# Eight-core hybrid encoder: the normed residual is transposed by transposing transfers instead of TensorE

**Profile.** One profiled execution on the slowest core, in us unless ns is written; L12 is line 12 of the kernel. 1 busy time (PEld: TensorE's weight loads), 2 busy tenths in 40 slices (PEclk: granted clock), 3 DMA queues, 4 the chain that ended last, 5 costly groups with the idle time before them and its releaser, 6 DMA issues.

```text
span 3160.8 us, 48516 instructions; the slowest of 8 cores (3143.3 to 3160.8 us)
## 1 busy us (share of the span) xinstructions
PE 2943.4 (93%) x15154; PEld 1379.3 (44%) x15154; DVE 1689.5 (53%) x3994; ACT 1052.8 (33%) x1744; POOL 774.7 (25%) x1378
## 2 busy tenths in 40 slices
PE   4679899979999999999999999999999999999996
PEld 2334444434444444444444444444444444444442
DVE  1344655463546656466455655466564664557436
ACT  3332332433332333324332343423333243322110
POOL 1332142413131141312231141411314122311001
PEclk8789999989999999999999999999999999999998
DMA  9348888965656566655665665664666556645642
GB/s 202 55 71 122 127 131 127 141 114 87 94 82 100 81 94 95 95 94 88 101 94 79 98 105 82 95 94 81 94 94 94 94 87 101 94 67 98 116 75 73
DMA packets 284369, 309.46 MB, mean 98 GB/s; under 512 B 12216, under 2 KB 275032, under 8 KB 284120
## 3 DMA queue, kind: packets, MB, share of 16 engines
q0 software_dynamic: 272512, 269.04, 57.7%
q1 hardware_dynamic: 11608, 37.31, 4.0%
HBM read 566.71 MB, written 8.65 MB: 182 GB/s over the span
## 4 chain that ended last, share of the span: by engine, by line
PE 75%; DVE 9%; issue 5%; DMA 5%; ACT 3%; POOL 1%; DVEq 0%; ACTq 0%; SPq 0%; POOLq 0%
PE PS L860 24%; PE PS L869 24%; PE PS L756 10%; PE PS L843 6%; PE PS L798 4%; PE PS L786 3%; DMA MR<-w_in 3%; DVE WS L1076 2%; DVE XF L1199 1%; PE PS L852 1%; DVE LST L1184 1%; DMA LNB<-ln_b 1%; DVE XF L1202 1%; PE PS L743 1%; ACT L913 1%
## 5 line engine op out<-in xcount | busy, mean ns | idle before, releaser
L869 PE MATMUL PS<-FR,H 128*128 128x512 bf16 x4096 | 929.6, 382 | 26.2 <-DVE XF L1221 20.9
L860 PE MATMUL PS<-XB,FR 128*128 128x512 bf16 x4096 | 919.4, 380 | 8.8 <-DVE XF L1221 3.6
L869 PEld LDWEIGHTS PS<-FR,H 128*128 128x128 bf16 x4096 | 396.9, 98 | 500.0 <-issue 45.9
L860 PEld LDWEIGHTS PS<-XB,FR 128*128 128x128 bf16 x4096 | 393.5, 98 | 474.6 <-issue 23.8
L756 PE MATMUL PS<-XB,MR 128*128 128x512 bf16 x2048 | 500.3, 394 | 32.8 <-DMA MR<-w_in 29.6
L1208 DVE TENSOR_TENSOR H<-H 128x512 bf16<-128x512 bf16 x512 | 214.2, 425 | 566.9 <-ACT H L998 562.5
L998 ACT ACTIVATE H<-PS 128x512 bf16<-128x512 f32 x512 | 291.4, 596 | 391.3 <-PE PS L860 390.5
L1221 DVE TENSOR_TENSOR XF<-XF,PS 128x512 f32<-128x512 f32 x384 | 258.5, 685 | 228.3 <-PE PS L869 227.0
L756 PEld LDWEIGHTS PS<-XB,MR 128*128 128x128 bf16 x2048 | 203.6, 101 | 284.1 <-issue 71.7
L612 POOL TENSOR_SCALAR DG<-IDENTB,WCVT 128x128 bf16<-128x128 bf16 x512 | 319.1, 636 | 0.2 <-issue 0.2
L900 ACT ACTIVATE XH<-XF 128x1024 bf16<-128x1024 f32 x112 | 118.3, 1056 | 552.7 <-DVE XF L1202 552.5
(11 more groups left out here) (124 smaller groups left out, 2443.7 us busy)
## 6 DMA issues: line engine op xcount, KB each, us to landing
FR<-w_ff POOLq DMA_DIRECT2D x144, 1024.0 KB, 9.9
MR<-w_in POOLq DMA_DIRECT2D x80, 1024.0 KB, 10.0
MR<-w_out POOLq DMA_DIRECT2D x32, 1024.0 KB, 10.1
LNG<-ln_g SPq DMA_DIRECT2D x19, 512.0 KB, 7.1
LNB<-ln_b SPq DMA_DIRECT2D x19, 512.0 KB, 8.5
XF<-x SPq DMA_DIRECT2D x16, 512.0 KB, 14.9
y<-XF SPq DMA_DIRECT2D x16, 512.0 KB, 2.7
WP<-w_pool POOLq DMA_DIRECT2D x4, 128.0 KB, 7.7
```

The source lines that it names most:

```text
L860: ins = e.matmul(ps[:, :], lhsT=W[:, k, (j % 4) * 128:(j % 4 + 1) * 128], rhs=XB[:, k, tok], start=k == 0, stop=k == 7)
L869: ins = e.matmul(ps[:, :], lhsT=H[:, j, p:p + 128], rhs=W[:, j, :], start=j == 0, stop=j == 7)
```

**Timings so far.**

- median of 3 runs: 3171.53 us (3163.88 to 3600.11)
- the profiled execution's own time: 3161.88 us
- its span (slowest core): 3160.8 us
- PE busy: 2943.4 us, 93%
- DVE / ACT / POOL busy: 1689.5 / 1052.8 / 774.7 us
- mean bytes moved: 98 GB/s
- granted TensorE clock, cores: 0.973 to 0.98
- chain that ended last: PE 75%, DVE 9%, issue 5%, DMA 5%, ACT 3%

**Computes.**

```python
for l in range(DEPTH):
    mix = hybrid_mixer(x, w_in[l], b_gate[l], w_conv[l], hn_g[l], w_pool[l], pool_scale[l], w_out[l])
    x = layer_norm(ALPHA * x + mix, ln1_g[l], ln1_b[l])
    x = layer_norm(ALPHA * x + squared_relu_mlp(x, w_ff1[l], w_ff2[l]), ln2_g[l], ln2_b[l])
```

**Modification.** Steps `tr1` and `tr2` (after the first and second norm) leave TensorE and ScalarE and become one transposing transfer a token tile, issued from SP, from XH straight to XB. They no longer take a PSUM bank. The cast of the next tile to XH, and the matmuls that read XB, wait for the transfer's landing. Step `tr0` (the input, once) stays on TensorE. In the table of lengths the two steps become 0.1 us on SP and 4.5 us on a resource of their own (XBAR), so the merged order of all steps is another.

```diff
-N_BANKS = {"gt2": 2, "oo": 2, "dc": 2, "gt0": 0, "hn": 0, "cast0": 0, "lns1": 0, "lna1": 0, "lns2": 0, "lna2": 0}
+N_BANKS = {"gt2": 2, "oo": 2, "dc": 2, "gt0": 0, "hn": 0, "cast0": 0, "lns1": 0, "lna1": 0, "lns2": 0, "lna2": 0, "tr1": 0, "tr2": 0}
...
     if k in ("lna1", "lna2"):
-        tr = ("tr" + k[3], l, s, i - 1, "PE")
+        tr = ("tr" + k[3], l, s, i - 1, "XBAR")
...
-    if k in ("tr0", "tr1", "tr2"):
+    if k == "tr0":
         return [("ACT", 1.05, ["PE"], 1)]
+    if k in ("tr1", "tr2"):
+        return [("SP", 0.1, [("lna" + k[2], l, s, i, "ACT")], 0), ("XBAR", 4.5, ["SP"], 0)]
...
@@ sp_program @@
+                elif kind in ("tr1", "tr2"):
+                    w = int(kind[2])
+                    n = g * 4 + i
+                    t = s * 4 + i
+                    q.wait_ge(act_xh[w], n + 1)
+                    e.dma_start_transpose(out=XB[:, :, t * 128:(t + 1) * 128], in_=XH[w - 1][:, :]).then_inc(xb_landed[w], 16)
...
@@ pe_program @@
-                elif kind in ("tr0", "tr1", "tr2"):
+                elif kind == "tr0":
...
-                    q.wait_ge(act_xb[1], g * 4 + 4)
+                    q.wait_ge(xb_landed[1], 16 * (g * 4 + 4))
...
@@ act_program @@
                 elif kind in ("lna1", "lna2"):
-                        if n:
-                            pl, ps_ = divmod((n - 1) // 4, 4)
-                            done(q, "tr%d" % w, pl, ps_, (n - 1) % 4)
-                        elif w == 1:
+                        q.wait_ge(xb_landed[w], 16 * n)
+                        if w == 1:
                             done(q, "tr0", 0, 3, 3)
                         q.wait_ge(dve_ap[w], 2 * n + 2)
                         e.activation(out=XH[w - 1][:, :], in_=XF[:, s * 4 + i, :], func=AF.Identity).then_inc(act_xh[w], 1)
...
-                elif kind in ("tr0", "tr1", "tr2"):
-                    w = int(kind[2])
+                elif kind == "tr0":
                     t = s * 4 + i
                     ps = bank(banks[0])[:, :].bitcast(BF16).rearrange("p (k t) -> p k t", t=128)
```

More of the change, by code:

```diff
@@ L94, in mlp_stream @@
     return w
-N_BANKS = {"gt2": 2, "oo": 2, "dc": 2, "gt0": 0, "hn": 0, "cast0": 0, "lns1": 0, "lna1": 0, "lns2": 0, "lna2": 0}
+N_BANKS = {"gt2": 2, "oo": 2, "dc": 2, "gt0": 0, "hn": 0, "cast0": 0, "lns1": 0, "lna1": 0, "lns2": 0, "lna2": 0, "tr1": 0, "tr2": 0}
 U = 0.2139
 PE_US = {"gate": 8 * U, "o": 8 * U, "pool": 8 * U, "proj": 8 * U, "v": 8 * U, "outp": 8 * U, "f1": 8 * U, "f2": 8 * U, "conv": 4 * U,
-         "pmap": U, "gt1": 0.3, "gt2": 0.5, "gt3": 0.3, "ktr": 0.45, "s": 0.4, "oo": 1.1, "dc": 0.5, "ht": 0.45, "tr0": 0.9, "tr1": 0.9, "tr2": 0.9}
+         "pmap": U, "gt1": 0.3, "gt2": 0.5, "gt3": 0.3, "ktr": 0.45, "s": 0.4, "oo": 1.1, "dc": 0.5, "ht": 0.45, "tr0": 0.9}
 SEM = 0.12
@@ L165, in needs @@
     if k == "gate":
-        return [("tr2", l - 1, s, 3, "ACT") if l else ("tr0", 0, s, 3, "ACT")]
+        return [("tr2", l - 1, s, 3, "XBAR") if l else ("tr0", 0, s, 3, "ACT")]
     if k == "gt1":
@@ L188, in needs @@
         return [("cast0", l, s, i, "ACT")]
-    if k in ("tr1", "tr2"):
-        return [("lna" + k[2], l, s, i, "ACT")]
     if k == "f1":
-        return [("tr1", l, s, 3, "ACT")]
+        return [("tr1", l, s, 3, "XBAR")]
     if k == "f2":
@@ L231, in schedule @@
     pos = dict.fromkeys(streams, 0)
-    free = dict.fromkeys(("PE", "ACT", "DVE", "POOL", "SP", "DMA"), 0.0)
+    free = dict.fromkeys(("PE", "ACT", "DVE", "POOL", "SP", "DMA", "XBAR"), 0.0)
     bank_free = [0.0] * 8
@@ L504, in build @@
         act_xh = {w: sem(f"act_xh{w}") for w in (0, 1, 2)}
-        act_xb = {w: sem(f"act_xb{w}") for w in (0, 1, 2)}
+        act_xb = sem("act_xb")
+        xb_landed = {w: sem(f"xb_landed{w}") for w in (1, 2)}
         act_hr = sem("act_hr")
@@ L518, in xb_in @@
             if l == 0:
-                q.wait_ge(act_xb[0], s * 4 + 4)
+                q.wait_ge(act_xb, s * 4 + 4)
             else:
-                q.wait_ge(act_xb[2], ((l - 1) * 4 + s) * 4 + 4)
+                q.wait_ge(xb_landed[2], 16 * (((l - 1) * 4 + s) * 4 + 4))
         def done(q, kind, l, s, i):
@@ L844, in pe_program @@
                     ins.then_inc(full[banks[0][0]], 1)
-                elif kind in ("tr0", "tr1", "tr2"):
-                    w = int(kind[2])
+                elif kind == "tr0":
                     n = g * 4 + i
-                    ps = bank(banks[0], act_xb[w], n + 1)[:, :].bitcast(BF16).rearrange("p (k t) -> p k t", t=128)
-                    q.wait_ge(act_xh[w], n + 1)
-                    xh = XH[1 if w == 2 else 0]
+                    ps = bank(banks[0], act_xb, n + 1)[:, :].bitcast(BF16).rearrange("p (k t) -> p k t", t=128)
+                    q.wait_ge(act_xh[0], n + 1)
+                    xh = XH[0]
                     for k in range(8):
@@ L900, in act_program @@
                         e.activation(out=XH[w - 1][:, :], in_=XF[:, s * 4 + i, :], func=AF.Identity).then_inc(act_xh[w], 1)
-                elif kind in ("tr0", "tr1", "tr2"):
-                    w = int(kind[2])
+                elif kind == "tr0":
                     t = s * 4 + i
                     ps = bank(banks[0])[:, :].bitcast(BF16).rearrange("p (k t) -> p k t", t=128)
-                    e.activation(out=XB[:, :, t * 128:(t + 1) * 128], in_=ps, func=AF.Identity).then_inc(act_xb[w], 1)
+                    e.activation(out=XB[:, :, t * 128:(t + 1) * 128], in_=ps, func=AF.Identity).then_inc(act_xb, 1)
                 elif kind == "gate":
```

**Estimate beforehand.** TensorE was taken to bound the kernel, its matmuls filling 93% of the span. From 3171.5 us, 71.4 (transposes) and 21.7 (cast waits) came off and 27 (mixer's weights) went on: 3105 us, range 3050 to 3260.

**Outcome.** Run time went up by 3.5%.

The change made the kernel slower: 3.5% (ratio to the kernel before 1.0351, 95% interval 1.0316 to 1.0386).

A forecast was written before the change was run, and what follows sets the result against it.

The forecast's parts named there:

- TensorE saves 71.4 us: On TensorE: 112 of 128 token tiles' transposes leave, saving seven eighths of the transposing line's 81.6 us, 71.4 us.
- The wait for casts goes, 21.7 us: TensorE's idle time before the transposes, waiting for casts of the normed residual, goes too: 21.7 us saved.
- The mixer's weights wait 27 us more: TensorE's 29.6 us wait for the mixer's weight tiles nearly doubles, as transposes want the same DMA engines: plus 27 us.
- The later start of the first matmuls is covered by the other stream: On TensorE: the first MLP and gate matmuls start later, but the other stream of work covers it; no term in the sum.
- ScalarE waiting for landings: ScalarE's cast waits for the previous transpose; at 8 us each, MLP banks stall, about 3245 us; slower by over 2%: 0.31.

**Why the prediction was wrong.**

It forecast 3105 us, 2% faster. The kernel took 3.5% longer than before, 3275 to 3289 us, outside the range of 3050 to 3260 us. The main cause of the measured outcome lies in the new order of the steps: it reloads the layer norms' scale and shift rows at places with no room for the load. With the rows loaded once (later norms then use the first norm's rows), the changed kernel took 1.0087 times the time of the kernel before instead of 1.0351, while the kernel before gains only 0.0065 by the same edit; the difference is 2.0 of the 3.5 points, some 63 us. VectorE reaches the first tile of a norm before its rows have landed and waits 80.7 us in all (15.8 before). The evictions (copies that empty a PSUM bank) stand behind it in its queue, so TensorE lacks a free bank: its wait for VectorE's evictions of the MLP grew from 24.5 to 99.6 us.

The order does this without any transfer: the new order with the transposes left on TensorE took 1.0301 (95% interval 1.0278 to 1.0324). That does not clear the transfers. Put alone into the old order, they took 1.0351 as well (1.0253 to 1.0449), by other waits, so the losses of the two parts don't add, and taking back either one alone leaves a loss of 3.0 to 3.5%.

Point by point:

- **The step that failed: the order was left out of the sum.** The prediction read the change as 112 transposes moved, and its sum has no term for the new order, though the diff says that the order is made from the table of lengths. That table has no entry for the row loads. With 4.5 us for a transfer in it, the order lets a tile's norm start only when the tile before it has landed, the tiles of the two norms come to stand side by side in it, and the one pair of row buffers is reloaded with no room: 27 loads instead of 19. (Worked out by `schedule` alone, without a run, 0.9 to 3.0 us in that place of the table give 19 loads and 6.0 us give 31.) The number alone isn't it: with a rule that cut the loads to 17, VectorE still waited 47.4 us for them and the kernel took 1.0275. What the order costs was 3.0 points without any transfer, where the prediction has nothing.
- **TensorE saves 71.4 us: too much.** It was seven eighths of the 81.6 us that the transposing line is busy. Matmul records overlap (each lasts about 220 ns), and busy time by line counts the overlap with the neighbours. The starts tell more; the kernel before, TensorE:

```profile
1006.09 0.61 PE L852 MATMUL PS<-IDENTB,XH 128*128 128x128 bf16 x8
1006.53 8.80 PE L860 MATMUL PS<-XB,FR 128*128 128x512 bf16 x40
1015.25 0.61 PE L852 MATMUL PS<-IDENTB,XH 128*128 128x128 bf16 x8
1015.73 10.52 PE L860 MATMUL PS<-XB,FR 128*128 128x512 bf16 x48
```

  The next matmul starts 0.44 to 0.48 us after the first transpose of a tile, so 112 tiles are worth some 50 us (112 x 0.45). In the new order with the rows loaded once, TensorE's busy time differed by 34.0 us between transposes on TensorE and transfers. Why this is less than 50 us stays open.
- **The wait for casts goes, 21.7 us: right.** It is gone.
- **The mixer's weights wait 27 us more: too much.** 29.6 us became 37.4, and a tile of weights landed after 10.9 us instead of 10.0. With the transposes put back on TensorE in the same order, it was 26.4 us and 10.0 us, so the transfers crowd the weights by some 11 us of waiting.
- **The later start of the first matmuls is covered by the other stream: right for TensorE's own wait.** It waited 1.3 us in all for a transpose to land.
- **ScalarE waiting for landings was named as the way to slower, and is real, but not the largest part.** ScalarE waits 84.7 us for landings; TensorE's wait for ScalarE's evictions of the MLP grew from about 2 to 34.5 us. The prediction set it at 1.5 us a tile beyond the gain, if a transfer took nearer 8 us, and came to 3245 us (with 1.5 us for each of 112 tiles added to the time after the saving, 3171.5 - 93.1 + 168 = 3246); the median transfer took 6.0 us. That 3245 us lies near the measured time is in good part luck, since the larger part of the loss came by the rows. With the new order and rows loaded once, the transfers cost 0.44 points on balance (1.0087 against 1.0043): TensorE is 34.0 us less busy and waits 37 us more for ScalarE's evictions of the MLP, so the saving is given back. In the old order they cost more: there, with 154.6 us of waiting for landings and 64.6 us of TensorE waiting for the gates, the transfers alone took 1.0351.
- **The rest.** The new order without reloads, transposes on TensorE, still took 1.1 points more than the old order without reloads (1.0043 against 0.9935). Which of its changes costs that was not isolated; among TensorE's waits the one for the gates differs most between the two, 22.7 us against 8.2. Nor was it tried whether an order that leaves room for the row loads would keep the transfers' saving.

**What to carry to other kernels.**

When a diff changes the lengths from which an order is worked out, the new order is a change of its own: compare the two orders for every resource that the table doesn't know, here one pair of buffers shared by two streams. A wait on an engine that is half idle can cost the bound engine its full length if evictions stand behind it in the same queue: here VectorE waited 64.9 us more for rows, and TensorE 75.1 us more for VectorE. Two parts of a change can each lose alone and together lose no more, so taking out one of them does not show what the other costs. And what a group of short matmuls costs is read from the start of the group to the start of the next, not from the busy time of its line.

**What the runs showed of the hardware.**

- A transposing transfer of a 128x1024 bf16 tile, SBUF to SBUF, landed after a median of 6.0 us (3.0 to 21.5) in the changed kernel, and after 3.8 us when only the row reloads, issued from the same queue, were left out. The queue that carries it, in the new order with the rows loaded once, with the 112 transfers and then without (packets, MB, share of 16 engines):

```profile
q1 hardware_dynamic: 124696, 47.81, 8.3%
```

```profile
q1 hardware_dynamic: 6424, 18.44, 1.7%
```

  From 8.3% of 3183.3 us and 1.7% of 3181.6 us, one transfer takes (264.2 - 54.1) / 112 = 1.9 us of all 16 engines, in packets of about 250 bytes: (124,696 - 6,424) / 112 = 1,056 packets for 256 KB. The Trainium skill, in "DMA: Bandwidth & Descriptors", section "Latency and other measured facts", gives 261 GB/s for a transposing transfer whose middle dimension is not contiguous, measured on one kernel; as an estimate from that page, 256 KB would take 1.0 us. These runs show about twice that in engine time, and more in landing time, with the engines 57% busy with weights.
- Issuing one transposing transfer held the SP queue for a median of 1.24 us (1.23 to 6.70) in the changed kernel. The change's table has 0.1 us for it.
- Eight transposes of 128 columns took 0.44 and 0.48 us from the start of the first to the start of the next matmul, 55 and 60 ns each, with a weight load for each one, at a granted clock of 1.00. The Trainium skill, in "TensorE: Matmul & The Clock Gate", section "Back-to-back issue gap", gives about 56 ns as the isolated gap of a matmul of 128 columns and about 81 ns in a sustained stream with weight loads. This trace, in the middle of a full stream, is near the first and well under the second.
- The granted clock was lower where TensorE stalled in the changed kernel: 1.00 in the 40 us ahead of the stalls around 1830 to 1862 us, 0.85 in that stretch, 0.95 in the 38 us after it.
